# Forgetting scores as three split products, and gate sums in two parts

## The edit

Queries, keys and cached keys of the forgetting branch are split into a rounded fp32r part (ScalarE) and a remainder (VectorE), one split in each of the first nine steps of the second layer's pipeline. The scores become three fp32r products, with the two heads alternating. The cumulative gates are kept in two fp32r parts, in 64 rows for each head, and the selection becomes an fp32r product over those 64 rows; the log gates' copies ahead of the cumulative sum are four instead of three, in 128 columns instead of 96. The diff shows ScalarE's part of a split first, then VectorE's.

```diff
+            extra = {1: [lambda: add("last_values", g=last.g, c=HC - 1)]}
...
+            for n, (which, c) in enumerate([(which, c) for c in range(HC) for which in ("q", "k")] + [("cached", 0)]):
+                extra.setdefault(n, []).append(fox_split(n, which, c))
+            attend(layer, [("mem", range(HC)), ("fox", range(FH))], extra)
...
-                for what in ((first, second)[n] if n < 2 else ()):
+                for what in extra.get(n, ()):
                     what()
...
+                elif s.kind == "fox_split":
...
+                    if s.which == "q":
+                        a.activation(HH[:, s.c], FQ[:, s.c], ACT.Copy).then_inc(fox_hi, 1)
+                    elif s.which == "k":
+                        a.activation(HL[:, s.c], FK[:, s.c], ACT.Copy).then_inc(fox_hi, 1)
+                    else:
+                        act.wait_ge(fk_stored[1], 16 * HC)
+                        a.activation(CFKH[:], CFKT[:], ACT.Copy).then_inc(fox_hi, 1)
...
-                    link(v.tensor_copy(FP[:], FT[:]))
-                    link(v.tensor_tensor(FT[:], FT[:], FP[:], ALU.subtract))
-                    for q0 in (32, 64):
-                        link(v.tensor_copy(FP[q0:q0 + 32], FT[q0:q0 + 32]))
-                    link(v.tensor_tensor(FT[64:96], FT[64:96], FP[64:96], ALU.subtract))
-                    link(v.tensor_copy(FP[64:96], FT[64:96]))
-                    link(v.tensor_scalar(NFP[:], FP[:], -1.0, None, ALU.mult))
-                    assert n[0] == F_STEPS
+                    v.tensor_scalar(NFP[:], FT[:], -1.0, None, ALU.mult).then_inc(f_steps, 1)
+                    dve.wait_ge(f_steps, 1)
+                    for q0 in (32, 96):
+                        v.scalar_tensor_tensor(NFP[q0:q0 + 32], FT[q0:q0 + 32], -1.0, NFP[q0:q0 + 32], ALU.mult,
+                                               ALU.subtract).then_inc(f_steps, 1)
...
+                elif s.kind == "fox_split":
+                    dve.wait_ge(fox_hi, s.n + 1)
+                    if s.which == "q":
+                        v.tensor_tensor(FQL[:, s.c], FQ[:, s.c], HH[:, s.c], ALU.subtract).then_inc(fox_lo, 1)
+                    elif s.which == "k":
+                        v.tensor_tensor(FKL[:, s.c], FK[:, s.c], HL[:, s.c], ALU.subtract).then_inc(fox_lo, 1)
+                    else:
+                        v.tensor_tensor(CFKL[:], CFKT[:], CFKH[:], ALU.subtract).then_inc(fox_lo, 1)
...
-                        for part in range(2 if two.t == TT else 1):
-                            for r in two.rows:
...
-                                q = FQ[rows, r.c, r.t * P:r.t * P + r.nq]
...
-                                t.matmul(scores_bank(r)[:, k0:k0 + n], q, k_, start=part == 0, stop=False)
+                        pe.wait_ge(fox_lo, FOX_SPLITS)
+                        for term, (qs, ks, cs) in enumerate(((HH, HL, CFKH), (FQL, HL, CFKH), (HH, FKL, CFKL))):
+                            for part in range(2 if two.t == TT else 1):
+                                for r in two.rows:
...
+                                    t.matmul(scores_bank(r)[:, k0:k0 + n], q, k_, start=term == 0 and part == 0, stop=False)
                         for r in two.rows:
-                            S = scores_bank(r)
+                            rows = slice(r.e * FD, (r.e + 1) * FD)
                             f0 = 0 if r.t < TT else L
-                            t.matmul(S[:, 0:r.nk], SEL[:, r.h, 0:r.nq], NFP[:, f0:f0 + r.nk], start=False, stop=False)
-                            t.matmul(S[:, r.nk - r.nq:r.nk], IDB[:, 0:r.nq], MASK[:, 0:r.nq], start=False,
+                            t.matmul(scores_bank(r)[:, 0:r.nk], SEL[rows, r.c, 0:r.nq], NFP[rows, f0:f0 + r.nk], start=False, stop=False)
+                        for r in two.rows:
+                            t.matmul(scores_bank(r)[:, r.nk - r.nq:r.nk], IDB[:, 0:r.nq], MASK[:, 0:r.nq], start=False,
                                      stop=True).then_inc(scores_ready, 1)
```

More of the change, by code:

```diff
@@ L235, in encoder_kernel, with attend @@
     w_down = [ins["w_down"][i].rearrange("(k p) n -> p k n", p=P) for i in range(DEPTH)]
-    def attend(layer, branches, first, second):
+    def attend(layer, branches, extra):
         twos = []
@@ L536, in encoder_kernel, with fox_split @@
         if layer == 0:
-            attend(layer, [("mem", range(HC))], [lambda: add("take_values", layer=layer, q=last.q, g=last.g)], [])
+            attend(layer, [("mem", range(HC))], {0: [lambda: add("take_values", layer=layer, q=last.q, g=last.g)]})
         else:
-            attend(layer, [("mem", range(HC)), ("fox", range(FH))], [], [lambda: add("last_values", g=last.g, c=HC - 1)])
+            extra = {1: [lambda: add("last_values", g=last.g, c=HC - 1)]}
+            def fox_split(n, which, c):
+                return lambda: add("fox_split", n=n, which=which, c=c, q=last.q, s=count["sq"], m=count["job"])
+            for n, (which, c) in enumerate([(which, c) for c in range(HC) for which in ("q", "k")] + [("cached", 0)]):
+                extra.setdefault(n, []).append(fox_split(n, which, c))
+            attend(layer, [("mem", range(HC)), ("fox", range(FH))], extra)
         add("late", sn=last.sn)
@@ L547, in encoder_kernel @@
     GATE_STEPS = 9
-    F_STEPS = 7
+    F_STEPS = 3
+    FOX_SPLITS = 2 * HC + 1
     DVE_CONSTS = 6 + sum(w - 1 for w in WINDOWS)
@@ L598, in encoder_kernel @@
         ACC = small("ACC", [P, T], F32)
-        NFP = small("NFP", [96, L + PAST + LS], BF16)
+        top[0] = max(top[0], o_third + (2 * NB - 4) * HALF * 4)
         third_end = top[0]
@@ L658, in encoder_kernel @@
         FQ = place("FQ", [P, HC, T], F32, a0 + 2 * MB)
+        FQL = place("FQL", [P, HC, T], F32R, a0 + 2 * MB)
         o_l3 = a0 + 2 * MB + HC * UW * 4
-        L3H = place("L3H", [P, NT + PK, 96], F32R, o_l3)
-        L3L = place("L3L", [P, NT + PK, 96], F32R, a0 + 4096)
+        L3H = place("L3H", [P, NT + PK, P], F32R, o_l3)
+        L3L = place("L3L", [P, NT + PK, P], F32R, a0 + 4096)
         WP = place("WP", [P, HC, P], F32, o_l3)
-        FP = place("FP", [96, L + PAST + LS], BF16, o_l3)
-        TRI = place("TRI", [P, L], F32R, o_l3 + (NT + PK) * 96 * 4)
-        assert o_l3 + (NT + PK) * 96 * 4 + L * 4 <= o_hl
+        NFP = place("NFP", [P, L + PAST + LS], F32R, o_l3)
+        TRI = place("TRI", [P, L], F32R, o_l3 + (NT + PK) * P * 4)
+        assert L + PAST + LS <= (NT + PK) * P and o_l3 + (NT + PK) * P * 4 + L * 4 <= o_hl and 4096 + (NT + PK) * P * 4 <= MB
         ZQ = place("ZQ", [P, HC, T], F32, b0 + 2 * MB)
@@ L669, in encoder_kernel @@
         HRAW = place("HRAW", [HIST, W2], F32, o_cfv)
-        SEL = place("SEL", [96, FH, P], BF16, o_cfv + PK * W2 * 4)
-        assert o_cfv + PK * W2 * 4 + FH * P * 2 <= o_raw
+        SEL = place("SEL", [P, HC, P], F32R, o_cfv + PK * W2 * 4)
+        assert o_cfv + PK * W2 * 4 + HC * P * 4 <= o_raw
         PR = place("PR", [P, 6, 512], F32, a0)
-        FT = place("FT", [96, L + PAST + LS], F32, a0)
+        FT = place("FT", [P, L + PAST + LS], F32, a0)
         PT = place("PT", [P, 4, 512], F32, b0)
@@ L677, in encoder_kernel @@
         CFK = place("CFK", [P, PK, W2], F32, a0 + MB + 4096)
+        CFKH = place("CFKH", [P, HC, PAST], F32R, a0 + MB + 4096)
         PST = place("PST", [HIST, 2, W2], F32, a0 + MB + 4096)
@@ L683, in encoder_kernel @@
         FK = place("FK", [P, HC, T], F32, c0)
+        FKL = place("FKL", [P, HC, T], F32R, c0)
         PW = place("PW", [P, 2, UW], F32, o_hl + XB // 2)
@@ L691, in encoder_kernel @@
         CFKT = place("CFKT", [P, HC, PAST], F32, o_c1)
+        CFKL = place("CFKL", [P, HC, PAST], F32R, o_c1)
         MKT = place("MKT", [P, HC, MT_TOK], F32, o_c1 + 4096)
@@ L746, in encoder_kernel @@
         sel_ready = sem("sel_ready")
+        fox_hi, fox_lo = sem("fox_hi"), sem("fox_lo")
         f_evac = sem("f_evac")
@@ L1015, in _ @@
                         gp.dma_start(CFV[:], ins["cache_fox_v"][0].rearrange("(t p) h d -> p t (h d)", p=P)).then_inc(fox_loaded, 16)
-                        g.memset(SEL[:], 0.0).then_inc(sel_ready, 1)
+                        g.memset(SEL[:].bitcast(F32), 0.0).then_inc(sel_ready, 1)
                         g.memset(TRI[:].bitcast(F32), 1.0).then_inc(sel_ready, 1)
@@ L1021, in _ @@
                                         pattern=[[1, L]], channel_multiplier=-1).then_inc(sel_ready, 1)
-                        for j in range(3):
-                            g.affine_select(out=SEL[:], in_=SEL[:], compare_op=ALU.not_equal, fill=1.0, base=-32 * j,
-                                            pattern=[[-1, FH], [0, P]], channel_multiplier=1).then_inc(sel_ready, 1)
+                        for j in range(4):
+                            g.affine_select(out=SEL[:], in_=SEL[:].bitcast(F32), compare_op=ALU.not_equal, fill=1.0,
+                                            base=-32 * j - j // 2, pattern=[[-2, HC], [0, P]], channel_multiplier=1).then_inc(sel_ready, 1)
```

(45 more changed lines are left out.)

## The program it belongs to

```python
def fox_attention(q, k, v, Fq, Fk, q_off):
    ...
        s = jnp.einsum('bqhd,bkhd->bhqk', qb, k).astype(jnp.float32) * FOX_SCALE
        s = s + jnp.swapaxes(fqb, 1, 2)[..., None] - Fk_t
        s = jnp.where(kpos[None, :] <= qpos[:, None], s, -jnp.inf)
        p = jax.nn.softmax(s, axis=-1).astype(v.dtype)
        return jnp.einsum('bhqk,bkhd->bqhd', p, v)
```

## The kernel as it stood

| what | before |
|---|---|
| time, median of 3 runs (range) | 1226.25 us (1225.66 to 1226.43) |
| span of the profiled execution (its own time is not listed apart from the three runs) | 1224.1 us |
| TensorE busy | 1208.8 us (99%) |
| VectorE busy | 983.7 us (80%) |
| ScalarE busy | 649.6 us (53%) |
| TensorE's share of the chain that ended last | 94% |
| second layer's attention, start of scores to start of the output projection | 704.4 to 779.3 us |
| of it, the forgetting scores' first and last products (L2082) | 724.6 to 773.7 us |
| granted TensorE clock in that stretch | 1.00 |

### Profiler output for the unedited kernel

One profiled execution on the slowest core, in us unless ns is written; L12 is line 12 of the kernel. 1 busy time (PEld: TensorE's weight loads), 2 busy tenths in 40 slices (PEclk: granted clock), 3 DMA queues, 4 the chain that ended last, 5 costly groups with the idle time before them and its releaser, 6 DMA issues.

```text
span 1224.1 us, 23230 instructions
## 1 busy us (share of the span) xinstructions
PE 1208.8 (99%) x9048; PEld 1167.6 (95%) x9048; DVE 983.7 (80%) x1605; ACT 649.6 (53%) x1175; POOL 88.9 (7%) x124
## 2 busy tenths in 40 slices
PE   8999999999999999999999999999999999999997
PEld 8998999999999999999989986899999999999997
DVE  6777558999999999976776377557999999999972
ACT  6657335454554555555754377534555555555542
POOL 2000000001001001102001100000001001100103
PEclk9999999999999999999999999999999999999999
DMA  7343222236325434525444310132134433532622
GB/s 229 121 138 106 67 74 86 74 88 141 96 87 121 109 96 106 132 86 158 138 129 124 99 40 2 36 87 86 53 101 116 114 95 96 125 104 83 163 62 86
DMA packets 198012, 124.08 MB, mean 101 GB/s; under 512 B 6419, under 2 KB 190131, under 8 KB 197648
## 3 DMA queue, kind: packets, MB, share of 16 engines
q1 hardware_dynamic: 185792, 101.23, 28.0%
q0 software_dynamic: 11920, 21.30, 7.7%
q10 hardware_dynamic: 192, 0.06, 0.0%
HBM read 106.67 MB, written 7.94 MB: 94 GB/s over the span
## 4 chain that ended last, share of the span: by engine, by line
PE 94%; DVE 2%; ACT 1%; DMA 1%; issue 1%; SPq 0%; DVEq 0%; ACTq 0%
PE ACCP L1854 32%; PE ACCP L1875 25%; PE MISC L1875 23%; PE ACCP L1967 3%; PE ACCP L2127 3%; PE ACCP L2098 2%; PE MISC L1891 1%; PE MISC L2069 1%; PE MISC L2082 1%; PE MISC L1897 1%; DMA XR<-in_x_prompt 1%; PE MISC L2086 1%; DVE XL L1579 0%; DVE ACC L1587 0%; DVE WL L1433 0%
## 5 line engine op out<-in xcount | busy, mean ns | idle before, releaser
L1102 ACT ACTIVATE WH<-RAW 128x1024 fp32r<-128x1024 f32 (+2 forms) x149 | 144.1, 967 | 140.9 <-PE ACCP L1854 120.6
L1120 ACT ACTIVATE EH<-SB 128x1024 fp32r<-128x1024 f32 (+1 forms) x116 | 112.6, 970 | 161.4 <-DVE SB L1458 80.6
L1433 DVE TENSOR_TENSOR WL<-RAW,WH 128x1024 fp32r<-128x1024 f32 (+2 forms) x148 | 166.2, 1123 | 17.5 <-ACT WH L1102 16.4
L1464 DVE TENSOR_TENSOR EL<-SB,EH 128x1024 fp32r<-128x1024 f32 (+1 forms) x116 | 128.7, 1109 | 5.5 <-ACT EH L1120 3.4
L1854 PE MATMUL ACCP<-XH,WH 128*128 128x288 f32 x512 | 111.2, 299 | 0.5 <-DVE XL L1579 0.5
L1854 PE MATMUL ACCP<-XH,WL 128*128 128x288 f32 x512 | 109.7, 296 | 0.0
L1854 PE MATMUL ACCP<-XL,WH 128*128 128x288 f32 x512 | 109.6, 296 | 0.0
L1875 PE MATMUL MISC<-BH,EH 128*128 128x288 f32 x360 | 106.7, 296 | 0.0
L1875 PE MATMUL ACCP<-BH,EH 128*128 128x288 f32 x360 | 106.6, 296 | 0.0
L1875 PE MATMUL ACCP<-BL,EH 128*128 128x288 f32 x360 | 106.2, 295 | 0.0
L1875 PE MATMUL MISC<-BL,EH 128*128 128x288 f32 x360 | 106.2, 295 | 0.0
(11 more groups left out here) (362 smaller groups left out, 3414.2 us busy)
## 6 DMA issues: line engine op xcount, KB each, us to landing
RAW<-in_w_gu SPq DMA_DIRECT2D x88, 512.0 KB, 4.1
RAW<-in_w_down SPq DMA_DIRECT2D x48, 384.0 KB, 3.9
RAW<-in_w_in SPq DMA_DIRECT2D x16, 512.0 KB, 5.1
RAW<-in_w_mem_kv SPq DMA_DIRECT2D x16, 512.0 KB, 3.7
RAW<-in_w_out SPq DMA_DIRECT2D x16, 512.0 KB, 3.9
X<-PC POOLq DMA_DIRECT2D x48, 144.0 KB, 2.9
RAW<-in_w_down SPq DMA_DIRECT2D x16, 256.0 KB, 2.7
RAW<-in_w_kv SPq DMA_DIRECT2D x8, 512.0 KB, 3.7
```

The lines of the kernel that those rows point to most:

```text
L1102: a.activation(panel_in(WH, w % SPLIT_SLOTS, p), panel_in(RAW, p % RAW_SLOTS, p), ACT.Copy).then_inc(split_ready(w, True)[0], 1)
L1120: a.activation(EH[:, first:first + n, 0:nh], mixtures(s)[:, first:first + n, 0:nh], ACT.Copy).then_inc(block_hi, n)
L1433: v.tensor_tensor(panel_in(WL, w % SPLIT_SLOTS, p), panel_in(RAW, p % RAW_SLOTS, p), panel_in(WH, w % SPLIT_SLOTS, p), ALU.subtract).then_ ...
L1464: v.tensor_tensor(EL[:, first:first + n, 0:nh], mixtures(s)[:, first:first + n, 0:nh], EH[:, first:first + n, 0:nh], ALU.subtract).then_in ...
```

## Expected

The prediction took TensorE to bound the forgetting attention, the stage that changes. From 1226.25 us it subtracted about 4 us of gain and added 1.3 us for splits: about 1223.5 us, range 1220.5 to 1227.2 us.

## Measured

Run time stayed within half a per cent, up by 0.37%.

| what | before | after |
|---|---|---|
| time, median (range) of 4 runs each | 1226.12 us (1225.66 to 1226.43) | 1231.03 us (1229.57 to 1231.32) |
| ratio to before, 95% interval | | 1.0037 [1.0025, 1.0049] |
| the profiled execution: its own time; its span | not listed apart; 1224.1 us | 1231.17 us; 1229.4 us |
| memory attention of the second layer, to the first forgetting scores | 20.25 us | 25.89 us |
| forgetting attention, to the output projection | 54.67 us | 53.08 us |

The account below looks back on a forecast made before the run.

Parts of the forecast that it names:

- the price of the splits: Memory attention steps: nine ScalarE copies and nine VectorE subtractions mostly hide, except in branch-closing steps and larger cached keys; 1.3 us added.
- VectorE's slack: Memory attention step of 2.19 us: VectorE idles 0.62 us, so most subtractions of about 0.7 us hide.
- The gain: Forgetting attention: 5.5 to 6.5 us saved by columns, perhaps 2 us lost again, about 4 us stay.
- The price of the products: Forgetting scores and gate sums: short-format columns at 0.465 ns, heads side by side; 1.1 to 1.4 us saved per chunk.
- TensorE sets the pace: Forgetting attention: TensorE works almost without a gap; its scores, turned probabilities and values bound the stage.
- 2 us in all: Forgetting attention: allowance for more weight loads at the shortest tiles and softmax waits TensorE now runs into.
- the shorter chain of the gate sums: Gate sums on VectorE: their shorter chain lies off the path; no time counted.
- The rival way: Forgetting scores: heads' products don't overlap on half the rows, 1.4 instead of 1.06 us, near 1230 us; slower overall 0.13.

## Looking back

### Why the prediction was wrong

I forecast 1223.5 us, faster by 2.7 us; the kernel took 1231.03 us, slower by 4.9 us. Three terms failed, the price of the splits above all: the traces show the changed kernel 5.64 us longer in the memory attention, 1.59 us shorter in the forgetting attention and 0.63 us longer ahead of both. That is 4.7 us of the 5.3 us by which the profiled executions differ; 0.18 us lie ahead of the gates and 0.44 us behind the attention.

**The term that decided it: 1.3 us for the splits.** The main cause of the slowdown is the nine splits in the steps of the memory attention: with them left out and everything else kept, the kernel took 1226.64 us, 4.4 us less and level with before (ratio 1.0001, interval 0.9992 to 1.0010). The step that failed was to read VectorE's slack from one step in the middle, 0.62 us idle of 2.19 us, and to let a subtraction of 0.7 us (it took 0.75 us) hide in it. That says how much work fits into a full pipeline, not what stands behind it in an engine's order while the pipeline fills. The subtraction of the second split (each split is a rounding copy on ScalarE and a subtraction on VectorE) stands ahead of the first scaling of probabilities, and waits for a copy that ScalarE can start only behind other copies. The first scaling came 4.75 us after the start of the memory stretch instead of 2.37 us, and TensorE stood 1.64 us. Moving the second and all later splits by one step, with all work kept, gave 1228.13 us, so 2.9 us hung on that place; the memory stretch of its trace was 2.83 us shorter. The other 1.5 us up to the kernel without splits are argued to be their work and their end: with the splits later TensorE was still idle 2.53 us of the memory stretch, 1.18 us of it for the cached keys' subtraction.

**What turned 1.6 us of waiting into more: the granted clock.** Behind the gap TensorE's clock fell to half for 6.8 us, although it was busy again all through, and the stretch held 3.4 us of work at full clock. A delay of 2.05 us at the same place in the kernel before, without any split, brought a gap of 1.45 us and the same fall in six of ten executions, with 4.7 us between those with it and those without. I had priced waits by their own length only. What the fall alone costs the changed kernel is not shown: the one of its four executions at a mean clock of 0.998 took 1229.57 us, against 1230.89 to 1231.32 us for the three at 0.995, but a single execution says little where the profiled ones differ by up to 2 us before they reach the change.

**VectorE more than ScalarE.** Without the nine subtractions, the copies kept, the kernel took 1226.77 us, 4.3 us less, and the first scaling came 2.60 us after the start of the memory stretch. The copies are not free: in that kernel's longest execution TensorE idled 1.32 us and the clock fell too. The median shows the subtractions as what has to go; how the cost divides when both are there was not settled.

**The gain: about 4 us net, of which the stretch shows 1.6 us.** The price of the products was right: two heads' products of 512 columns overlap, 0.24 us for both, and the scores of a pair with sums and masks fell from 1.62 to 1.24 us at the last tile, from 1.31 to 1.04, from 0.99 to 0.81, and rose from 0.67 to 0.72 us at the shortest. That is 0.78 us for a chunk where I had summed 1.1 to 1.4 us by columns. The step that failed next is that TensorE sets the pace: 2 us in all were set aside for its new waits and the short tiles, but of the 0.78 us only 0.23 us came out of a chunk, since TensorE now waits 0.54 us for ScalarE's copies of turned probabilities. With one product instead of three and no splits, 3.1 us more came off where columns say 6, and 4.3 us by the six of its ten executions whose mean clock shows no fall. With the gate sums alone TensorE was busy 1.25 us less in the stage and the stage was not shorter (54.81 us against 54.67 us).

**The gates' copies, set at nothing.** I had called the shorter chain of the gate sums off the path, and set nothing for the longer copies of the log gates ahead of it. Behind those VectorE now comes over 1 us later to a remainder that TensorE needs for its sums, TensorE waits 0.24 us for it, and from the last weight subtraction ahead of the gates to the start of the memory scores it takes 65.76 to 65.78 us in each of the six kernels with the new gate sums, against 65.13 and 65.14 us in the two without: 0.63 us. So the kernel without splits gains 1.5 us in the forgetting stage and gives 0.6 us of it back ahead of the attention.

**What stays open.** The kernel without splits still took the time of before and not 0.9 us less. The profiled executions differ by up to 2 us where they reach the gates (638.76 to 640.73 us), in work that the change does not touch; that of the kernel without splits came there 1.18 us later than that of before, and lost 0.80 us more behind the attention. The reason for either was not found. Single times of the kernel before range from 1225.4 to 1228.2 us, so differences of about 1 us between medians are weak evidence, and the 4.4 us of the splits are well clear of that. How the 5.64 us divide between the gap, the clock and the splits' own work is open too.

**The rival way.** The strongest way to slower that I named, heads that do not overlap, did not happen; its time, near 1230 us, came close to the measured one by chance, since what happened instead is another mechanism.

### What to carry to other kernels

Before moving work onto engines with idle time, look at the fill of the pipeline as well as at its steady state: an operation that waits for another engine's result holds up whatever stands behind it on its own engine, and here, by the run with the splits one step later, the place of one subtraction ahead of the first scaling goes with 2.9 of the 4.9 us. Put such work behind the operation that feeds the limiting engine. Count a gap on a busy TensorE at more than its length where the trace shows the granted clock fall behind it, and count a shortened product only up to the next engine's chain. Price the work added ahead of the changed stage too: the longer log-gate copies cost 0.63 us there and were forecast at nothing.

### What the runs showed of the hardware

In four traces the granted clock fell to half (0.50, its 1.2 GHz level) behind a wait of TensorE. In the changed kernel it fell 0.8 us behind a gap of 1.64 us and stayed there for 6.8 us; in the kernel before, with the first scaling held up, 1.7 us behind a gap of 1.45 us, for about as long. With the copies kept and the subtractions left out it fell behind waits of 0.87 and 0.31 us, and with no splits and one product right behind one of 0.57 us. Waits of 0.69 and 1.18 us in the kernel with the splits one step later, and of 0.49 us in the kernel before, left it at 1.00, and the held-up kernel did not show the fall in four of ten executions. So the length of the gap alone does not decide it, and these runs do not show what does. The Trainium skill, "TensorE: Matmul & The Clock Gate", section "What's actually happening", names two levels of the gate, half and full; the traces agree, with 0.50 and 1.00.

Short-format products of two heads in different halves of the rows ran side by side: two of 512 columns took 0.23 to 0.24 us together, as long as the 512 columns of a single product would take at 0.465 ns a column (an estimate from the cumulative gate sums, 1.19 us for 2,560 columns). The Trainium skill says in the same page, section "The mechanism", that matmuls in different row groups overlap; the trace agrees for this format.
